# First expert pair of a mixture layer: order of loads, buffers, gather and output projection

## The diff under test

The first body is written out ahead of the loop. Its 24 chunks take the ten buffers in turn, and chunks 0 to 9 are issued ahead. Chunks 0 to 3 hold one row block of both experts instead of two of one, so each is free after one step of k. Both `w_out` chunks are column halves instead of row halves; the four groups of the projection run column by column, and the first half is free after its second group. The gather of the first pair is split in four parts by row tile and half; three run ahead of the products and the last after two steps of k. The two row sums (`ada_rows`), the count of members, and the exponentials move behind the first products. `h2T` and the temporary of the residual sum move to other areas.

```diff
+FIRST_SLOT_OF = [6, 7, 8, 9, 4, 5, 0, 1, 2, 3] + [6, 7, 8, 9, 4, 5, 0, 1, 2, 3] + [6, 7, 8, 9]
 AHEAD = 8
-FIRST_AHEAD = [0, 1, 2, 3, 4, 5, 6, 7, 12, 13]
+FIRST_AHEAD = [0, 1, 2, 6, 4, 5, 3, 7, 8, 9]
...
-    jobs += [("out00", "dve"), ("const", "dve"), ("out01", "dve"), ("out10", "dve"), ("h2T00", "act"), ("h2T01", "act")]
-    jobs += [("out11a", "dve"), ("logits0", "dve"), ("h2T10", "act"), ("out11b", "dve"), ("rank0", "dve")]
-    jobs += [("h2T11", "act"), ("logits1", "dve"), ("adab6", "act"), ("adab7", "act"), ("rank1", "dve"), ("count", "dve")]
+    jobs += [("out00", "dve"), ("const", "dve"), ("out10", "dve"), ("h2T00", "act"), ("out01", "dve")]
+    jobs += [("out11a", "dve"), ("h2T01", "act"), ("logits0", "dve"), ("h2T10", "act"), ("out11b", "dve")]
+    jobs += [("h2T11", "act"), ("rank0", "dve"), ("logits1", "dve"), ("rank1", "dve")]
+    jobs += [("adab6", "act"), ("count", "dve"), ("adab7", "act")]
...
-CHUNKS += [("wout", i, "out11b") for i in range(2)]
+CHUNKS += [("wout", 0, "out10"), ("wout", 1, "out11b")]
...
-        h2T = hT
+        h2T = view(area_2, 0, [KT, P])
...
-        moe_flat = [ring[:, (NF + n) % WEIGHT_SLOTS, :] for n in range(WEIGHT_SLOTS)]
-        moe_flat[4:4] = [area_614[:, 2048:2048 + CHUNK], area_614[:, 6144:6144 + CHUNK], None]
-        moe_flat.append(area_3h[:, 2048:2048 + CHUNK])
+        moe_flat = [ring[:, n % WEIGHT_SLOTS, :] for n in range(NF - 3, NF)] + [area_3h[:, 2048:2048 + CHUNK]]
+        moe_flat += [area_614[:, 2048:2048 + CHUNK], area_614[:, 6144:6144 + CHUNK]]
+        moe_flat += [ring[:, n % WEIGHT_SLOTS, :] for n in range(NF - 6, NF - 3)] + [None]
...
-            return a["w_out"][0, i * W:(i + 1) * W, :].rearrange("(k p) m -> p k m", p=P)
+            return a["w_out"][0, :, i * W:(i + 1) * W].rearrange("(k p) m -> p k m", p=P)
...
+            def load_step(b, c, j, first=False):
+                row = 2 * P * (c // 2)
+                src = a["w_gu"][0, bass.ds(j * 4 + 2 * b, 2), row:row + 2 * P, :]\
+                    .rearrange("e (p k) m -> p e k m", k=2)[:, :, c % 2, :]
+                sp.dma_start(moe_slot(b, c, first), src)\
+                    .then_inc(moe_chunk_landed(b, c, first), 16)
...
+                ring_free = {0: NF - 6, 1: NF - 5, 2: NF - 4, 6: NF - 3, 7: NF - 2, 8: NF - 1}
                 for n in FIRST_AHEAD:
-                    slot = SLOT_OF[n]
-                    if slot < 4:
-                        wait_freed(NF + slot - WEIGHT_SLOTS)
-                    elif slot == 4:
+                    if n in ring_free:
+                        wait_freed(ring_free[n])
+                    elif n == 4:
                         sp.wait_ge(merge_done, 1)
-                    elif slot == 6:
+                    elif n == 3:
                         sp.wait_ge(products_ready, JOB["mod2T3"] + 1)
-                    elif slot in (7, 8):
-                        wait_freed(NF + slot - 3 - WEIGHT_SLOTS)
-                    elif slot == 9:
-                        sp.wait_ge(products_ready, JOB["logits1"] + 1)
-                    load_moe(n // PAIR_CHUNKS, n % PAIR_CHUNKS, 0)
+                    elif n == 9:
+                        sp.wait_ge(products_ready, JOB["out11b"] + 1)
+                    if n < 4:
+                        load_step(0, n, 0, first=True)
+                    else:
+                        load_moe(0, n, 0, first=True)
...
             def out_rows(name, t, c0, cols):
                 b = job(name)
+                wait_chunk(pe, "wout", c0 // W)
                 for k in range(KT):
-                    w = slot_view("wout", k // WT)
+                    w = slot_view("wout", c0 // W)
                     ins = pe.matmul(b[:, 0:cols], merged[:, k, t * P:(t + 1) * P],
-                                    w[:, k % WT, c0:c0 + cols], start=k == 0, stop=k == KT - 1)
+                                    w[:, k, c0 % W:c0 % W + cols], start=k == 0, stop=k == KT - 1)
                 end(ins)
...
+            out_rows("out10", 1, 0, W)
+            turn_h2(0, 0)
             out_rows("out01", 0, W, W)
-            out_rows("out10", 1, 0, W)
+            out_rows("out11a", 1, W, W // 2)
+            turn_h2(0, 1)
             for c in range(2):
-                turn_h2(0, c)
-            out_rows("out11a", 1, W, W // 2)
-            raw_logits(0)
+                raw_logits(0, c)
             turn_h2(1, 0)
             out_rows("out11b", 1, W + W // 2, W // 2)
...
+            def gather_first(g, t):
+                pe.wait_ge(h2_ready, 2 + t * (1 + g))
+                pe.wait_ge(member_ready, t + 1)
+                o = open_misc(pe, 0, f"gather_a{g}")
+                for kk in range(4):
+                    c = (4 * g + kk // 2 * 2) * P + kk % 2
+                    ins = pe.matmul(o[:, kk * P:(kk + 1) * P], h2[:, t, c:c + 2 * P - 1:2],
+                                    member[:, t, 0:2, :].rearrange("p e s -> p (e s)"),
+                                    start=t == 0 and kk == 0, stop=t == TT - 1, skip_group_check=True)
+                if t:
+                    misc_end(ins)
             def router():
+                raw_logits(1, 0)
+                turn_h2(1, 1)
+                rank(0)
+                raw_logits(1, 1)
+                gather_first(0, 0)
+                rank(1)
+                gather_first(1, 0)
+                gather_first(0, 1)
                 for n in range(4):
                     wait_emptied(pe, before_in_bank(n, len(JOBS)))
                 pe.wait_ge(bias_landed, 16 * 6)
                 gate_bias(0, 0, 0)
-                rank(0)
-                turn_h2(1, 1)
-                raw_logits(1)
+            def later_rows():
                 ada_rows(6)
-                ada_rows(7)
-                rank(1)
                 b = job("count")
                 end(pe.matmul(b[:, 0:TT * EXPERTS], ones[:, :], mask.rearrange("p t e -> p (t e)"),
                               start=True, stop=True))
-            def gate_up(i, b, p, last=False):
+                ada_rows(7)
...
-                by_step = last and b == 1
+                by_step = range(6, KT) if last and b == 1 else range(0, 4) if opening else ()
                 for k in range(KT):
-                    if k % 4 == 0:
+                    if opening and k < 3:
+                        pe.wait_ge(first_rows, k + 1)
+                    elif k % 4 == 0 or (opening and k == 3):
                         wait_misc_out(pe, i, f"gather_{s}{k // 4}")
+                    if opening and k == 2:
+                        gather_first(1, 1)
                     if b == 1 and k in (1, 3, 4, 5):
                         scatter(i, "a", 0, (1, 3, 4, 5).index(k))
                     if k == 6:
                         turn(i, f"turn_{s}", b, p)
-                    if by_step and k >= 6:
-                        wait_moe_chunk(pe, i, b, k)
-                        w = [moe_slot(b, k)[:, e, :] for e in range(2)]
+                        if opening:
+                            later_rows()
+                    if k in by_step:
+                        wait_moe_chunk(pe, i, b, k, first)
+                        w = [moe_slot(b, k, first)[:, e, :] for e in range(2)]
...
+            def exponentials():
+                for t in range(TT):
+                    act.wait_ge(top_ready, t + 1)
+                    act.activation(raised[:, t, :], logit[:, t, 0:EXPERTS], ACT.Exp, bias=top_s[:, t, 0:1])\
+                        .then_inc(top_exp, 1)
...
-            def gathered(i, s, g):
+            def gathered(i, s, g, one_by_one=False):
                 b = misc_product(act, i, f"gather_{s}{g}")
                 for kk in range(4):
                     k = 4 * g + kk
                     ins = act.activation(xT[:, k, :], b[:, kk * P:(kk + 1) * P], ACT.Identity,
                                          bias=shift2[:, k:k + 1], scale=scale2[:, k:k + 1])
+                    if one_by_one and kk < 3:
+                        ins.then_inc(first_rows, 1)
                 ins.then_inc(misc_out["act"], 1)
...
-            def body(i):
+            def body(i, first=False):
                 for b, s in enumerate("ab"):
                     for g in range(2):
-                        gathered(i, s, g)
+                        gathered(i, s, g, one_by_one=first and b == 0 and g == 0)
+                    if first and b == 0:
+                        exponentials()
+                        copy_out("adab6", mod_half(6))
+                        copy_out("adab7", mod_half(7))
...
+            dve.wait_ge(router_scaled, 1)
             add_branch(0, "out00", 0, 0, W)
             b = product(dve, "const")
             emptied_here(dve.tensor_tensor(router_const[:, :], b[:, 0:EXPERTS], b_router[:, :], ALU.add))
             emptied_here.wait()
-            add_branch(1, "out01", 0, W, W)
             dve.wait_ge(x1_squared, 1)
             step(dve.tensor_scalar(g2_ss[:, 0:1], x1_ss[:, 0:1], D * EPS, None, ALU.add))
```

(141 more changed lines are left out.)

54 lines of the change are left out of this document (20 added, 34 removed).

## The computation

```python
x = x + g1 * (merged @ w_out[l])
h = rmsnorm(x, norm2_g[l]) * (1.0 + sc2) + sh2
x = x + g2 * moe(h, w_router[l], b_router[l], w_gu[l], b_gu[l], w_down[l], b_down[l])

# moe: t is h as 256 rows of 1024
logits = (t @ w_r + b_r).astype(jnp.float32)
top_v, top_i = lax.top_k(logits, TOP_K)             # 4 of 32
top_w = jax.nn.softmax(top_v, axis=-1)
comb = jnp.sum(jax.nn.one_hot(top_i, N_EXPERTS, dtype=jnp.float32) * top_w[..., None], axis=1)
def body(e, acc):
    gu = t @ w_gu[e] + b_gu[e]                      # (256, 1024) @ (1024, 2048)
    g, u = jnp.split(gu, 2, axis=-1)
    g = jnp.minimum(g, SWIGLU_LIMIT)
    u = jnp.clip(u, -SWIGLU_LIMIT, SWIGLU_LIMIT)
    hdn = (u + 1.0) * (g * jax.nn.sigmoid(SWIGLU_ALPHA * g))
    y = hdn @ w_dn[e] + b_dn[e]                     # (256, 1024) @ (1024, 1024)
    return acc + comb[:, e][:, None] * y
```

## Baseline

| | |
|---|---|
| time, median of 3 runs | 1287.55 us (1287.28 to 1287.77) |
| span of the profiled execution | 1285.7 us |
| TensorE busy | 1213.0 us (94%) |
| VectorE, ScalarE busy | 407.6 us (32%), 200.3 us (16%) |
| HBM read, over the span | 473.70 MB, 369 GB/s |
| share of the chain that ended last | PE 64%, DMA 31% |

### Profiler output for the unedited kernel

The page is one execution under the profiler, slowest core; times in us unless marked ns, Lnnn a source line. Parts: engine busy times, 40 slices in busy tenths (PEclk is TensorE's granted clock), DMA queues, the critical chain, the costliest instruction groups (busy, mean ns, idle before and its releaser), DMA issues.

```text
span 1285.7 us, 14060 instructions
## 1 busy us (share of the span) xinstructions
PE 1213.0 (94%) x5542; PEld 580.8 (45%) x5542; DVE 407.6 (32%) x781; ACT 200.3 (16%) x402; POOL 33.1 (3%) x50
## 2 busy tenths in 40 slices
PE   6999999999999999999999998989999999989897
PEld 1777478888554343334333333433333333333332
DVE  5178895885312211121121112121311211121213
ACT  3222004230131010011101001100111010011100
POOL 3300100001000000000000000000000000000000
PEclk9999999999999999999999999999999999999999
DMA  9953442879599999999999999999999999999995
GB/s 372 378 183 121 142 162 97 312 286 385 239 371 401 428 426 426 427 429 427 429 428 429 428 429 427 427 430 426 430 427 429 427 428 427 430 427 427 427 426 216
DMA packets 52643, 475.22 MB, mean 370 GB/s; under 512 B 3985, under 2 KB 4145, under 8 KB 23938
## 3 DMA queue, kind: packets, MB, share of 16 engines
q1 hardware_dynamic: 51474, 471.26, 88.2%
q0 software_dynamic: 1136, 3.51, 0.8%
HBM read 473.70 MB, written 1.05 MB: 369 GB/s over the span
## 4 chain that ended last, share of the span: by engine, by line
PE 64%; DMA 31%; DVE 2%; ACT 1%; issue 1%; SPq 1%; DVEq 0%
PE bank L1183 17%; DMA ring_sb<-w_down 15%; DMA area_3h_sb<-w_down 15%; PE bank L1282 12%; PE bank L887 10%; PE bank L1138 5%; PE bank L1298 3%; PE bank L1041 3%; PE bank L896 3%; PE bank L1082 2%; PE bank L1152 1%; DMA ring_sb<-w_ada 1%; DVE area_sb L1909 1%; PE bank L1238 1%; PE bank L812 1%
## 5 line engine op out<-in xcount | busy, mean ns | idle before, releaser
L1183 PE MATMUL bank<-ring_sb,area_sb 128*64 128x512 f32 x1280 | 343.5, 597 | 5.1 <-DMA ring_sb<-w_gu 4.9
L1282 PE MATMUL bank<-ring_sb,area_sb 128*64 128x512 f32 x752 | 225.6, 604 | 23.6 <-DMA ring_sb<-w_down 9.6
L1183 PEld LDWEIGHTS bank<-ring_sb,area_sb 128*64 128x64 f32 x1280 | 107.2, 137 | 179.3 <-issue 177.5
L1183 PE MATMUL bank<-area_sb 128*64 128x512 f32 x640 | 172.6, 597 | 9.4 <-DMA ring_sb<-w_gu 9.4
L887 PE MATMUL bank<-area_3h_sb,ring_sb 128*128 128x256 f32 x704 | 154.2, 379 | 0.0
L887 PEld LDWEIGHTS bank<-area_3h_sb,ring_sb 128*128 128x128 f32 x704 | 133.2, 190 | 20.1 <-issue 1.8
L1282 PEld LDWEIGHTS bank<-ring_sb,area_sb 128*64 128x64 f32 x752 | 67.8, 138 | 125.3 <-issue 117.1
L2168 DVE TENSOR_SCALAR area_sb<-bank 128x512 f32<-128x512 f32 x32 | 22.1, 691 | 274.0 <-PE bank L1183 274.0
L1183 PEld LDWEIGHTS bank<-area_sb 128*64 128x64 f32 x640 | 53.8, 137 | 116.3 <-issue 116.3
L2192 DVE TENSOR_TENSOR area_sb<-area_sb,bank 128x512 f32<-128x512 f32 x64 | 44.1, 688 | 172.6 <-PE bank L1298 172.6
L2199 DVE TENSOR_TENSOR area_sb<-bank,area_sb 128x512 f32<-128x512 f32 x32 | 22.1, 692 | 237.8 <-PE bank L1282 222.3
(11 more groups left out here) (283 smaller groups left out, 858.5 us busy)
## 6 DMA issues: line engine op xcount, KB each, us to landing
ring_sb<-w_gu SPq DMA_DIRECT2D x80, 2048.0 KB, 26.9
ring_sb<-w_down SPq DMA_DIRECT2D x47, 2048.0 KB, 24.6
area_sb<-w_gu SPq DMA_DIRECT2D x40, 2048.0 KB, 35.8
ring_sb<-w_in SPq DMA_DIRECT2D x14, 2048.0 KB, 10.3
ring_sb<-w_ada SPq DMA_DIRECT2D x12, 2048.0 KB, 10.3
area_3h_sb<-w_gu SPq DMA_DIRECT2D x8, 2048.0 KB, 36.3
area_sb<-w_down SPq DMA_DIRECT2D x8, 2048.0 KB, 35.6
area_3h_sb<-w_down SPq DMA_DIRECT2D x7, 2048.0 KB, 37.5
```

Of the source, the lines that this page charges most:

```text
L1183: ins = pe.matmul(bank[n][r, :], xT[:, k, r], w[e][:, n * 512:(n + 1) * 512], start=False, stop=k == KT - 1, skip_group_check=True)
L1282: ins = pe.matmul(bank[4 + n][r, :], hidT[:, k, e * SLOTS:(e + 1) * SLOTS], w[e][:, kk // 2, kk % 2, n * 512:(n + 1) * 512], start=False, ...
```

## A guess before measuring

The weight stream sets the pace from about 620 us, TensorE is behind before that. At load 32, 1.4 us in hand less TensorE's 0.6 us delay leaves 0.8 us gained: 1286.8 us, range 1284.3 to 1289.3.

## Timing with the edit

The kernel needs nearly the same time, 0.17% more.

The changed kernel takes 1290.42 us (median of 15 runs, 1286.78 to 1291.88), the kernel before 1287.52 us (median of 15 runs, 1286.10 to 1288.71). The ratio is 1.0017 with a 95% interval of 1.0010 to 1.0025: slower by 2.9 us, where 1286.8 us was forecast, and outside the range.

What follows compares the result with a forecast made beforehand.

Steps and rivals of the forecast that it cites:

- the stream's lead would be given back at full buffers: Weight stream after the seam: nearly all its lead is given back, because a stream that is ahead runs into full buffers.
- some 8 us of lead: Weight stream at 365 us, by the profile rows: could be about 8 us ahead, with most of the third gap closed.
- load 32: Reuses a buffer TensorE frees at the third pair's second row block; gain at most 1.4 us plus what TensorE gained.
- load 24: Reuses a buffer that TensorE frees at the sixth row block of the second pair.
- The load that reuses the first `w_out` buffer: Load 7, at the seam: starts after the third projection group instead of the last.
- The 1.4 us that the old stream was said to have in hand at load 32: First issue there lands in about 8.8 us, against 7.4 us with nothing queued: only some 1.4 us in hand.
- the one on TensorE: Up to load 32: TensorE gains little and reaches that load about 0.6 us later.
- the tighter row of logits, choice and rank: TensorE ahead of the first products: the new order tightens this row, priced at 1.7 us of waiting.
- The case that was named for the other side: Row of rank, members and gather waits 3 us more, stream stalls at loads 24 and 32: 1289.5 us.
- the first products would start 2.3 us earlier: First expert products, after the gather's end at 363.3 us: 2.3 us earlier, by moving work behind them.
- The moved work: Row sums 1.8 us, count, and a quarter of the gather 1.0 us: behind the first products, still before load 32.

## Looking back

### Why the prediction was wrong

The main cause of the slowdown is the granted clock of TensorE, as the traced run of the changed kernel shows it (1291.17 us, its span 2.9 us longer than that of the traced kernel before). Between the output projection and the first expert products it was granted at 0.51 from 355 to 362 us, which cost 3.0 us; TensorE came 3.44 us later to the third expert pair, and the weight stream, which waits there for TensorE to free its buffers, ended 3.05 us later.

The change moved the wide products (the bias of the first sums, two row sums) out of this stretch, and left transposes, logits of 32 columns and 0.86 us of waiting. The same run of products, from the second half of the logits to the end of the gather, took 7.53 us at the lower level and 4.49 us with two wide products added in the stretch, where the clock held. With the four bias products put back alone the clock stayed at 1.00, the first expert products started 39.2 us after the projection's start instead of 42.3 us, and the time was 1288.39 instead of 1290.42 us (another chip, with a kernel before of 1286.77 instead of 1287.52 us). What of that stretch, the transposes, the narrow logits or the wait, makes the clock fall was not taken apart.

How much of the 2.9 us between the medians is the clock's stays open. About 0.8 us of them lie outside the span (last point below), and some 2.2 us inside (1288.0 us against an estimated 1285.75 us, which is the 1287.52 us of the kernel before less the 1.77 us between its time and span). With the bias products put back the median span was 0.7 us above that of the kernel before, so about 1.5 us came back, part of it because they fill an idle gap; by the times it is 1.3 us (0.09% above the kernel before instead of 0.17%), with intervals that overlap. With the two added products the median span stayed 2.3 us above, of which some 0.9 us are their own cost.

Step by step:

- That the stream's lead would be given back at full buffers was right. The prediction saw some 8 us of lead and gave nearly all of it back at load 32, the ninth of the third pair, for which TensorE frees a buffer early in that pair, and at load 24, eight loads earlier. The stream is idle again for 7.1 us between 430 and 490 us. On top of the kernel with the bias products put back, letting the load that reuses the first `w_out` buffer start after the last projection group again changed the time by 0.3 us. Cutting TensorE's scatter products in the first pair gained 2.7 us of span in the new load order, and nothing in the old one (1286.66 against 1286.77 us).
- That the lead would be some 8 us at 365 us, with most of the gap at 365 to 375 us closed, was too much: the DMA share rose from 0.61 to 0.91 at 330 to 345 us, 4.5 us, but stayed at 0.75 at 365 to 375 us. With the bias products put back it was 0.99 there. As the lead is given back, this did not decide the time.
- The 1.4 us that the old stream was said to have in hand at load 32 was too much. With TensorE 3.44 us later at the third pair the stream ended 3.05 us later, so 0.4 us were in hand, by the two traces. With TensorE 3.42 us earlier there, in the kernel before with short scatter products, its stream ended only 0.17 us earlier: the old stream could not follow.
- The step that failed is the one on TensorE: that it reaches load 32 about 0.6 us later. It came 3.44 us later. The sum priced the tighter row of logits, choice and rank at 1.7 us of waiting. With the clock held this row, and all up to the third pair, costs 1.0 us more than before (151.9 us from the projection's start before; 153.8 us with two filling products in the gap, of which some 0.9 us is their own cost by the 1.80 us that they took and the 0.86 us of idle time that they filled). The clock's fall came on top with 3.0 us, and no term of the sum had it; the projection itself began 0.6 us earlier: 1.0 + 3.0 - 0.6 = 3.4 us. The case that was named for the other side, a row that waits 3 us longer and a time of 1289.5 us, had the right size and another mechanism.
- That the first products would start 2.3 us earlier failed likewise: 0.5 us earlier in the trace, and 3.0 us with the bias products in the gap (39.2 us after the projection's start, where the kernel before took 42.2 us).
- The moved work was priced at 1.8 us for the row sums, 1.0 us for a quarter of the gather and a little for the count, and took about that: 0.87 and 1.12 us, the count included, and 1.14 us. It also brought a wait of 0.67 us, as the second row sum takes the bank that ScalarE has first to copy. That is part of the 1.0 us.
- The load that reuses the first `w_out` buffer was said to start after the third projection group; in the new order it is the second. Nothing hung on it.
- Some 0.8 us of the result is outside the span: the time exceeds the span by 2.57 us in the changed kernel's profiled execution, and by 1.77 us in the median of 32 runs of the kernel before. The prediction reckoned with spans alone.

The runs of the changed kernel fit the cause, but weakly: its four shortest, 1286.78 to 1287.20 us, have a mean granted clock of 0.993 to 0.995 over the span, the other eleven, 1288.92 to 1291.88 us, of 0.989 to 0.992. The clock by stretch is known of the profiled one only (1291.17 us), so that the short ones escaped this fall is not shown, and the mean over the span counts other falls too: by windows of 5 us the trace has five more after 700 us, that of the kernel before three. The Trainium skill, "TensorE: Matmul & The Clock Gate", Part 1, says that the same kernel can have a different number of slow products at its start from run to run. The traces here agree that falls vary: eight products near 93 us took 5.40 us in the run with the two added products and 3.70 us in that of the changed kernel, with the same work ahead of them. The kernel before has single long runs too, up to 1290.57 us, whose traces are not at hand.

### What to carry to other kernels

Before giving a weight stream a longer lead, ask which engine frees its buffers: here 4.5 us of added products on TensorE in the first of sixteen pairs came out whole at the end, and a lead of one load was worth nothing. When products are moved out of a stretch of waits and narrow work, ask what is left there for TensorE; with wide products that had to be done anyway in that gap the clock held, in four traces of four. A sum over such a stretch should carry a branch with the products at the lower level.

### What the runs showed of the hardware

- The clock fell to 0.51 after a stretch with only 0.86 us of idle time between 352 and 355 us, and stayed there for some 7 us although TensorE was busy throughout. Products of 512 columns put in that stretch went with a clock of 1.00: 1.80 us of them in one trace, 1.07 us in four. Nearly as much idle time at 355 to 362 us went with a clock of 1.00 in the kernel before (0.69 us) and with the bias products put back (0.74 us), so idle time alone does not tell the cases apart. The Trainium skill, "TensorE: Matmul & The Clock Gate", Part 1, gives 1.2 GHz for the cold state of the clock gate and 2.4 GHz for the warm one. The 0.51 over the 7 us agrees with the lower.
- The difference between the time and the span took two values, whatever the run: 1.76 to 1.78 us in the median for the kernel before, its variant with short scatter products, and the two with added products; 2.54 to 2.59 us for the changed kernel and the other three. What sets it was not tried.
- Half-width rows of `w_out` moved more slowly. The two loads landed later after their issue (median, before and after):

```profile
ring_sb<-w_out SPq DMA_DIRECT2D x2, 2048.0 KB, 14.1
...
ring_sb<-w_out SPq DMA_DIRECT2D x2, 2048.0 KB, 15.7
```

  It is 15.7 to 15.9 us in all six traces with half-width rows and 14.1 and 14.5 us in the two without. From 290 to 300 us the stream moved 386 to 395 GB/s instead of 421 and 424 GB/s, at nearly the same DMA share (1.05 and 1.06). It did not delay the projection, which began at 320.74 us after and at 321.33 us before.
- From 500 to 620 us, behind the first pairs, the pace is 428 GB/s in both kernels.
